# Interleaving gate and up in the second token half at the feed-forward entry

### What does this kernel compute?

```python
x = x + rmsnorm(m, g_post_mix)
h = rmsnorm(x, g_pre_ffn)
f = jax.nn.silu(h @ w_gate) * (h @ w_up)
x = x + rmsnorm(f @ w_down, g_post_ffn)
```

### What was edited?

In `normed_units` with `norm` = 1 the second half no longer runs unit by unit. It runs in eight steps of two chunks (12 matmuls each): gate 0-1, up 0-1, gate 2-3, up 2-3, gate 4-5, up 4-5, gate 6-7, up 6-7. `unit_half` gets `skip` (first chunk within the unit) and `closes` (whether this step releases the slot). The wait for the root stands ahead of the first step of up. The orders of ScalarE, VectorE and SyncE stay as they are.

```diff
@@ -583,27 +583,27 @@
             transpose = nc.tensor.transpose
 
             def unit_half(layer, pos, ks, source, group, half, first, last, done=None,
-                          tile_ready=lambda k: None, after_two=lambda: None):
+                          tile_ready=lambda k: None, after_two=lambda: None, skip=0, closes=True):
 
                 s = SLOT[pos]
                 if half == 0:
                     pe.wait_ge(w_hi_made[s], USES[s] * layer + NTH[pos] + 1)
                     pe.wait_ge(w_lo_made[s], USES[s] * layer + NTH[pos] + 1)
-                for i, k in enumerate(ks):
+                for i, k in enumerate(ks, skip):
                     if i == 2:
                         after_two()
                     tile_ready(k)
                     hi, lo = source(k)
-                    begins, ends = first and i == 0, last and i == len(ks) - 1
+                    begins, ends = first and i == 0, last and k == ks[-1]
                     for ct in range(2):
                         out = ps[:, 4 * group + 2 * half + ct, 0:H2]
                         wh, wl = (w[s][:, i, P * ct:P * ct + P] for w in (w_hi, w_lo))
                         pe.matmul(out, wh, hi[:, cols(half)], start=begins, stop=False)
                         pe.matmul(out, wl, hi[:, cols(half)], start=False, stop=False)
                         mm = pe.matmul(out, wh, lo[:, cols(half)], start=False, stop=ends)
-                if half:
+                if half and closes:
                     mm.then_inc(w_used[s], 1)
-                elif done is not None:
+                elif not half and done is not None:
                     mm.then_inc(done.sem, 1)
 
             def unit(layer, pos, ks, source, group, first, last, done=None, before_half=lambda half: None):
@@ -639,6 +639,8 @@
 
 
                 for half in range(2):
+                    if half and norm:
+                        break
                     for i in range(4):
                         def h_ready(k):
 
@@ -654,6 +656,19 @@
                             sum_last()
                         if (half, i) == ((0, 2) if norm else (1, 0)):
                             sum_squares(layer, pre_acc, 6 * norm + 3, pre_sum, 6, 0)
+                if norm:
+                    for i, two in ((0, 0), (2, 0), (0, 1), (2, 1), (1, 0), (3, 0), (1, 1), (3, 1)):
+                        kh = i % 2
+                        def h_ready(k):
+
+                            n = 16 * norm + 8 + k + 1
+                            pe.wait_ge(h_hi_made.sem, h_hi_made.at(layer, n))
+                            pe.wait_ge(h_lo_made.sem, h_lo_made.at(layer, n))
+                        if (i, two) == (2, 0):
+                            pe.wait_ge(pre_root.sem, pre_root.at(layer, 2 * norm + 1))
+                        unit_half(layer, pos + i, range(4 * kh + 2 * two, 4 * kh + 2 * two + 2), from_g, i // 2, 1,
+                                  kh == 0 and two == 0, kh == 1 and two == 1, None,
+                                  h_ready if i < 2 else (lambda k: None), skip=2 * two, closes=(two == 1))
                 pe.wait_ge(*out)
                 sum_squares(layer, pre_acc, 6 * norm + 6, pre_sum, 4, 1)
```

### What does the profiler show before the change?

How to read it: one execution, slowest core, us unless ns; L and a number is a source line. 1 busy time by engine, 2 the same in 40 slices (tenths; PEclk the granted TensorE clock), 3 DMA queues, 4 the chain that set the end, 5 groups by cost and what they waited for, 6 DMA issues and landing times.

```text
span 1321.9 us, 24718 instructions
## 1 busy us (share of the span) xinstructions
PE 1277.1 (97%) x10285; PEld 1248.3 (94%) x10285; DVE 881.0 (67%) x1262; ACT 543.6 (41%) x851; POOL 37.5 (3%) x64
## 2 busy tenths in 40 slices
PE   7999999999899999999999999999998999999997
PEld 7999998989899999999999999898998999999996
DVE  5746787497888887422486567837788888871225
ACT  5432234454544446222353412344634444462222
POOL 3000002000000000000030000100000000000000
PEclk9999999999999999999999999999998999999998
DMA  7322223223233332221352222232413333232221
GB/s 237 98 79 80 66 65 101 81 80 97 66 109 106 97 104 81 72 88 63 113 166 81 80 66 65 81 87 63 128 56 92 100 100 102 64 105 72 88 88 68
DMA packets 144551, 120.16 MB, mean 91 GB/s; under 512 B 5609, under 2 KB 141049, under 8 KB 144185
## 3 DMA queue, kind: packets, MB, share of 16 engines
q1 hardware_dynamic: 141248, 108.45, 27.5%
q0 software_dynamic: 2752, 9.05, 2.5%
q10 hardware_dynamic: 440, 1.09, 0.2%
HBM read 113.87 MB, written 4.69 MB: 90 GB/s over the span
## 4 chain that ended last, share of the span: by engine, by line
PE 83%; DVE 12%; ACT 2%; issue 2%; DMA 1%; ACTq 0%; DVEq 0%; SPq 0%
PE ps L601 18%; PE ps L603 18%; PE ps L602 18%; PE ps L990 8%; PE ps L991 8%; PE ps L992 8%; DVE x L1434 1%; DVE t_lo L1820 1%; DVE y L1429 1%; DVE w_lo L1398 1%; DVE r_post L1418 1%; DVE g_lo L1457 1%; PE ps L634 1%; PE ps L754 1%; DVE rn L1584 1%
## 5 line engine op out<-in xcount | busy, mean ns | idle before, releaser
L1398 DVE TENSOR_TENSOR w_lo<-w_raw,w_hi 128x1024 fp32r<-128x1024 f32 (+1 forms) x144 | 165.9, 1161 | 200.8 <-ACT w_hi L1060 200.4
L990 PE MATMUL ps<-t_hi,g_whi 128*128 128x272 f32 x896 | 259.9, 290 | 10.9 <-ACT g_whi L1306 8.8
L991 PE MATMUL ps<-t_hi,g_wlo 128*128 128x272 f32 x896 | 260.0, 290 | 0.0
L992 PE MATMUL ps<-t_lo,g_whi 128*128 128x272 f32 x896 | 259.6, 290 | 0.0
L601 PE MATMUL ps<-h_hi,w_hi 128*128 128x272 f32 x832 | 248.6, 299 | 5.8 <-ACT h_hi L1080 2.9
L603 PE MATMUL ps<-h_lo,w_hi 128*128 128x272 f32 x832 | 241.4, 290 | 0.0
L602 PE MATMUL ps<-h_hi,w_lo 128*128 128x272 f32 x832 | 241.2, 290 | 0.0
L1060 ACT ACTIVATE w_hi<-w_raw 128x1024 fp32r<-128x1024 f32 (+1 forms) x144 | 144.2, 1008 | 211.0 <-DMA w_raw<-in_w_down 130.0
L601 PE MATMUL ps<-f_hi,w_hi 128*128 128x272 f32 x704 | 204.3, 290 | 4.1 <-DVE w_lo L1398 4.1
L603 PE MATMUL ps<-f_lo,w_hi 128*128 128x272 f32 x704 | 203.9, 290 | 0.0
L602 PE MATMUL ps<-f_hi,w_lo 128*128 128x272 f32 x704 | 203.8, 289 | 0.0
(11 more groups left out here) (206 smaller groups left out, 2064.6 us busy)
## 6 DMA issues: line engine op xcount, KB each, us to landing
w_raw<-in_w_in SPq DMA_DIRECT2D x52, 512.0 KB, 3.8
w_raw<-in_w_down SPq DMA_DIRECT2D x36, 512.0 KB, 3.4
g_blk<-in_w_gate SPq DMA_DIRECT2D x64, 256.0 KB, 3.1
g_blk<-in_w_up SPq DMA_DIRECT2D x64, 256.0 KB, 3.2
w_raw<-in_w_out SPq DMA_DIRECT2D x16, 512.0 KB, 3.5
w_raw<-in_w_gate SPq DMA_DIRECT2D x12, 512.0 KB, 3.7
w_raw<-in_w_up SPq DMA_DIRECT2D x12, 512.0 KB, 3.8
w_raw<-in_w_down SPq DMA_DIRECT2D x16, 256.0 KB, 2.7
```

The costliest lines, as they stand in the source:

```text
L990: pe.matmul(out, wh, t_hi[i][:, k, :], start=begins and k == 0, stop=False, skip_group_check=True)
L991: pe.matmul(out, wl, t_hi[i][:, k, :], start=False, stop=False, skip_group_check=True)
L992: mm = pe.matmul(out, wh, t_lo[i][:, k, :], start=False, stop=(k == 3), skip_group_check=True)
L1398: vec.tensor_tensor(w_lo[s][:, 0:nk, :], w_raw[s][:, 0:nk, :], w_hi[s][:, 0:nk, :], ALU.subtract)\
```

### How long did it take before?

| what | value |
|---|---|
| time, median of 3 | 1322.11 us |
| profiled execution: time, span | 1323.66 us, 1321.9 us |
| TensorE matmul busy | 1277.1 us (97%) |
| VectorE, ScalarE busy | 881.0 us (67%), 543.6 us (41%) |
| granted TensorE clock, mean | 0.987 |
| load of a unit of w_gate, issue to landing | 3.7 us |
| split of a weight unit, ScalarE / VectorE | 1008 ns / 1161 ns (means) |
| TensorE waits for g_lo, 262 to 325 us | 3.6 us in 6 waits |
| layer 2: root of half 0, next pair's half 1 begins | 933.31 us, 945.00 us |

### What happened to the run time?

Run time went up by 1.6%.

The changed kernel takes 1343.99 us (median of 6 runs, 1342.69 to 1346.29), the kernel before in the same runs 1323.21 us (6 runs): a ratio of 1.0162, 95% interval 1.0141 to 1.0183. By this ratio that is 21.4 us more (20.8 us by the medians), where 13.9 us were forecast and 1341 us was the upper end of the range.

The account below looks back on a forecast made before the run. TensorE was taken to bound the feed-forward entry. The end of up 3.8 us late, then the late slot, made some 6.8 us a layer, 13.6 us in both: 1336 us predicted, range 1329.5 to 1341.

Parts of the forecast that it names:

- Main cause: Feed-forward entry, half 1: TensorE waits for the root of half 0 before up's first step, from about 282.1 to 287.1 us.
- The second stop: Gate's second slot closes at about 296.2 instead of 288 us; the next half begins at about 305 rather than 298.24.
- The step that failed: Behind the wait for the root, seven steps of 12 matmuls at 1.5 us each; no term for a lower clock.
- its first part, the end of up: In half 1 of the feed-forward entry, the end of up moves from 293.94 to about 297.7 us, losing 3.8 us.
- The other side: If the root came before TensorE asks, only 2 us of chunk gaps go: 1320 us; chances faster 0.02, same 0.06.

### Why was the prediction right in its mechanism and too small in its size?

**Main cause, as forecast.** The interleaving lets up begin after two chunks of gate, and up's bank holds the sum from which ScalarE still has to make the root. TensorE stood for that root 4.88 us in each layer, which it did not do before. The prediction had it standing 5 us, from 282.1 to 287.1 us. With only this wait moved ahead, in the old order of products, the kernel took 1335.13 us beside 1325.19 us of the kernel before, a ratio of 1.0085, or 11.3 us; with ScalarE's root moved ahead of the four pairs that it stood behind, the interleaved kernel fell from 1343.99 to 1328.95 us.

**The second stop, as forecast.** The slot of gate's second weight unit is released by the seventh of eight steps, and the load, ScalarE's split and VectorE's split that wait for it stand ahead of the root and the reciprocal of half 1 in program order. The next pair's half 1 then stood 3.58 us in layer 1 and 4.61 us in layer 2. With these two splits moved behind the root, the reciprocal and the scaling, that stop was 0.20 us, as in the kernel before, and the kernel took 1334.45 us: about 10 us less than the changed kernel.

The Trainium skill states on the page "TensorE: Matmul & The Clock Gate", section "Architectural detail: the array is 16× 32×32, not 1× 128×128", that ScalarE and VectorE take their queues strictly in order. The trace agrees: the root of half 1 began at 305.47 us, right behind the split, although the matmuls of its sum of squares had begun at 301.71 us and lasted 1.08 us.

**The step that failed: the clock behind a stop.** The prediction added up both stops as if TensorE ran on behind them at full speed: seven steps of 1.5 us behind the first, and 6.8 us a layer in all. The slow matmuls behind a stop had no term in the sum, and no reason was given. They are the main part of what the forecast missed. The 13 matmuls behind the first stop started 0.23 us apart in place of 0.13, at a granted clock of 0.52, which put 1.3 us on the end of up and so on the release of the slot; behind the second stop some fifteen more were slow in layer 1 and twelve in layer 2. With TensorE kept at work through both stops by extra matmuls, the clock was 1.00 and the kernel took 1337.07 us, inside the forecast range. From VectorE's reciprocal of half 0 to that of half 1 the two layers then lost 6.94 and 7.22 us, where the forecast had 6.8. So the sum of the waits was right within half a microsecond a layer, and that was no luck: its first part, the end of up, came 3.74 us late in both layers where 3.8 were forecast. The low clock added most of the 6.9 us between the two kernels.

This could have been read from the kernel before. At its start TensorE stands 2.90 us for the first tile of layer 1 (timeline of TensorE, then busy time by stretch with the granted clock):

```profile
17.00 0.41 PE L601 MATMUL ps<-h_hi,w_hi 128*128 128x272 f32 x1 [2.90 <-ACT h_hi L1080]
17.21 0.43 PE L602 MATMUL ps<-h_hi,w_lo 128*128 128x272 f32 x1
```
```profile
18.00:20.00 2.00, 2.00 (x11) 2.00 (x10) 2.00 (x4) 2.00 (x4) 2.00 (x4) 0.50 0.89 338
```

The matmuls behind it take 0.43 us and start 0.23 us apart. At the feed-forward entry of the kernel before no wait was longer than 0.9 us and the clock stayed at 1.00, so the rows there hid the term; a stop of five microseconds had to be priced by the row at 17 us, the longest stop of these matmuls in that trace.

The same page of the Trainium skill states, in "Part 1: The HAM clock gate (the "warmup" mystery)", that the half-rate clock is TensorE's default and that activity releases it. The trace agrees as to the activity, with 0.52 behind a stop of 4.88 us, and with 1.00 where extra matmuls filled that stop. That the clock begins at half rate it does not show: the profile of the kernel before gives 1.00 from its first matmul at 5.02 us on.

**A smaller term.** In the changed kernel layer 2 lost 9.56 us between the two reciprocals where layer 1 lost 8.54. The chain differs in the load of the late weight unit: from the end of its issue to ScalarE's split it took 4.7 us in layer 2 (956.22 to 960.91) and 3.7 us in layer 1 (300.84 to 304.50). With TensorE kept at work it took 3.7 us in layer 2 too, so about 1 us of the difference between the two profiles is the load and not the clock. Why that load was slower stays open.

**The other side.** The prediction priced the case that the root is never waited for at 2 us of gain. With the root of half 0 ahead of the four pairs and the split of the late weight unit behind the root of half 1, the interleaved kernel gained 3.3 us (ratio 0.9975, interval 0.9962 to 0.9989), 1.4 us a layer by the distance of the two reciprocals. So the exchange of weights and banks every two chunks had no cost that these runs show; what was lost came from the two waits and what followed them, the clock above all.

### What carries over to other kernels?

When work is moved forward on one engine, take along every wait that the moved piece carries, and look where the engine it waits for writes that signal: here the wait was for a buffer shared with another reduction, and free only because it stood late. Then follow what is released later (a ring slot) into the in-order queues of the other engines, where a load that comes late holds up short work that doesn't need it. Price a TensorE stop of some microseconds with the slow matmuls behind it, by a row of the same trace in which it has stood as long.

### What did the runs show of the hardware?

The clock fell in two ways. Behind the stop of 4.88 us, and behind one of 3.65 us in the interleaved kernel with the root moved early, the first matmuls were slow at once. Behind the stop of 3.58 us the first three ran at full speed (0.12 to 0.23 us between starts), and the clock fell some half a microsecond after work had begun again, to recover at 313.4 us. With that stop filled by extra matmuls the clock stayed at 1.00. So TensorE can be slowed while it works, on account of a pause that is over, and the slow matmuls need not stand right behind the wait that caused them.

The length of a wait alone does not decide whether the clock falls. Behind the first pair of layer 2, where the change touches nothing, TensorE waits in both kernels for ScalarE at the same instruction. In the profile of the kernel before it waited 1.97 us, and the clock fell one microsecond after work had begun again; in the profile of the changed kernel it waited 2.37 us, and the clock stayed at 1.00:

```profile
1002.54 0.36 PE L990 MATMUL ps<-t_hi,g_whi 128*128 128x272 f32 x1 [1.97 <-ACT g_whi L1306]
1004.00:1008.00 4.00, 4.00 (x23) 4.00 (x22) 2.98 (x6) 0.65 (x2) 0.00 (x0) 0.62 0.13 38
```
```profile
1024.63 0.36 PE L1005 MATMUL ps<-t_hi,g_whi 128*128 128x272 f32 x1 [2.37 <-ACT g_whi L1321]
1026.00:1030.00 4.00, 4.00 (x35) 4.00 (x34) 4.00 (x8) 1.44 (x3) 0.00 (x0) 1.00 0.13 40
```

There the changed kernel's lag behind the kernel before shrank by 1.5 us, from 22.09 to 20.58 us. So two profiles of the same instructions can differ by a microsecond or two for no reason that lies in the change.
